# Scaling a residual copy on another engine, and loading a recurrent stage in smaller pieces

### What is the reference?

```python
xp = layer_norm(x_prompt, ln_in_g, ln_in_b)     # x0, kept for the residual
...
h = x * (1 + sc_m) + sh_m
proj = h @ w_in                                  # split over three mixers A, B, C
...
bconv, new_bconv = causal_dwconv(bqkv, b_conv_c, b_conv_w)
bq, bk, bv = jnp.split(jax.nn.silu(bconv), 3, axis=-1)
ob, new_ssm = gated_delta(bq, bk, bv, gdec, beta, b_ssm_c, CHUNK)   # B: state carried from chunk to chunk
oc = sb_prompt(cq, ck, cv)                       # C: stick-breaking attention over all keys
...
x = layer_norm(ALPHA * x + g_m * mix, ln1_g, ln1_b)
```

### Which lines change?

The two passes over `x0T` move from GpSimd, between two groups of the front stage, to the end of VectorE's program in that stage. In the delta stage, from tile 6 on the features come in three pieces of 128 KB, the second and third issued when the first and second product of the round (`Y_done`) are finished; the keys and the values come in 16 pieces of 128 KB each, one of either in each round, behind its last but one and its last product.

```diff
-            def scale_x0():
-                pool.wait_ge(s["x0_kept"], 2 * (XT - HALO_TILE))
-                wide = lambda name: param(K, name).unsqueeze(2).to_broadcast([P, DC, COLS])
-                pool.tensor_tensor(x0T[:], x0T[:], wide("ln_in_g"), ALU.mult)
-                pool.drain()
-                pool.tensor_tensor(x0T[:], x0T[:], wide("ln_in_b"), ALU.add)
...
-                if g == LAST:
-                    scale_x0()
                 store_tokens(g)
...
             dve.drain()
             dve.sem_inc(s["last_kept"], 1)
+            dve.wait_ge(s["x0_kept"], 2 * (XT - HALO_TILE))
+            wide = lambda name: param(K, name).unsqueeze(2).to_broadcast([P, DC, COLS])
+            dve.tensor_tensor(x0T[:], x0T[:], wide("ln_in_g"), ALU.mult)
+            dve.drain()
+            dve.tensor_tensor(x0T[:], x0T[:], wide("ln_in_b"), ALU.add)
...
+            def load_features(n, f0, f1):
+                src = slice(SEQ, SEQ + DEC_T) if sample(n) else slice((n - 1) * P, n * P)
+                m = src.stop - src.start
+                sp.dma_start(chT[:, slot(n), J + f0:J + f1, 0:m], S["convT"][f0:f1, :, src].rearrange("f p t -> p f t")
+                             ).then_inc(loaded[slot(n)], 16)
...
-                sp.dma_start(chT[:, slot(n), J:, 0:m], S["convT"][:, :, src].rearrange("f p t -> p f t")).then_inc(loaded[slot(n)], 16)
+                if n < SLOTS:
+                    load_features(n, 0, 2 * J)
...
-            def load_keys_and_values(g):
...
+            def load_keys(t):
+                sp.dma_start(K["ckT"][:, :, PAD + t * P:PAD + (t + 1) * P], S["ckT"][:, :, t * P:(t + 1) * P].rearrange("a p t -> p a t")
+                             ).then_inc(kv_ahead, 16)
+
+            def load_values(t):
+                sp.dma_start(K["cv_rows"][:, t], S["tok"][PAD + t * P:PAD + (t + 1) * P, 0:C_W]).then_inc(kv_ahead, 16)
...
             for k in range(1, STEPS):
+                ticks = [(k + a, l) for a, l in turns if has(k + a, l)]
                 if SLOTS <= k + 4 < STEPS:
                     load(k + 4)
+                    for i, f0 in enumerate(range(0, 2 * J, 2)):
+                        if i:
+                            sp.wait_ge(s["Y_done"], Y_count[ticks[i - 1]])
+                        load_features(k + 4, f0, f0 + 2)
                 if k == 4:
                     store_sample_states()
-                if k % 2 == 0 and k // 2 in range(1, GROUPS + 1):
-                    if k == 2:
-                        sp.wait_ge(s["kT_blank"], 1)
-                    load_keys_and_values(GROUPS - k // 2)
+                if k == 1:
+                    sp.wait_ge(s["kT_blank"], 1)
+                sp.wait_ge(s["Y_done"], Y_count[ticks[-2]])
+                load_keys(TILES - k)
+                sp.wait_ge(s["Y_done"], Y_count[ticks[-1]])
+                load_values(TILES - k)
             store_states()
```

More of the change, by code:

```diff
@@ L1621, in stage_delta @@
         late = lambda n: n % LATE
-        load_count = lambda n: 16 * sum(3 if q in outputs else 2 for q in range(n % SLOTS, n + 1, SLOTS))
+        load_count = lambda n: 16 * sum((3 if q < SLOTS else 5) - (q not in outputs) for q in range(n % SLOTS, n + 1, SLOTS))
         def at(h):
@@ L1713, in _ @@
             for k in range(1, STEPS):
+                ticks = [(k + a, l) for a, l in turns if has(k + a, l)]
                 if SLOTS <= k + 4 < STEPS:
                     load(k + 4)
+                    for i, f0 in enumerate(range(0, 2 * J, 2)):
+                        if i:
+                            sp.wait_ge(s["Y_done"], Y_count[ticks[i - 1]])
+                        load_features(k + 4, f0, f0 + 2)
                 if k == 4:
                     store_sample_states()
-                if k % 2 == 0 and k // 2 in range(1, GROUPS + 1):
-                    if k == 2:
-                        sp.wait_ge(s["kT_blank"], 1)
-                    load_keys_and_values(GROUPS - k // 2)
+                if k == 1:
[4 more added lines that the diff above has]
+                load_values(TILES - k)
             store_states()
-            sp.wait_ge(kv_ahead, 16 * 2 * GROUPS)
+            sp.wait_ge(kv_ahead, 16 * 2 * TILES)
             sp.wait_ge(s["state_stored"], 64)
```

### What did one profiled run look like?

One profiled execution on the slowest core, in us unless ns is written; L12 is line 12 of the kernel. 1 busy time (PEld: TensorE's weight loads), 2 busy tenths in 40 slices (PEclk: granted clock), 3 DMA queues, 4 the chain that ended last, 5 costly groups with the idle time before them and its releaser, 6 DMA issues. The chain is left out here.

```text
span 1192.3 us, 34602 instructions; the slowest of 8 cores (1175.9 to 1192.3 us)
## 1 busy us (share of the span) xinstructions
PE 1026.4 (86%) x14654; PEld 896.3 (75%) x14654; DVE 682.9 (57%) x1420; ACT 484.4 (41%) x1098; POOL 284.3 (24%) x509
## 2 busy tenths in 40 slices
PE   3689999996999566898988899986698989999995
PEld 2567878776999545787877788874366889999994
DVE  2577584854833453565545566644865567777343
ACT  0336263561324231243434443433356465555332
POOL 0010110103010263556345545522200050000000
PEclk9689999988999875899989999998998989999998
DMA  8677868642345202102021100001921425655532
GB/s 262 212 232 212 256 212 247 193 160 90 92 149 156 56 4 71 52 4 69 18 66 52 32 25 23 4 3 37 267 75 54 132 84 174 177 162 174 162 107 40
DMA packets 68825, 136.99 MB, mean 115 GB/s; under 512 B 11552, under 2 KB 36960, under 8 KB 68672
## 3 DMA queue, kind: packets, MB, share of 16 engines
q1 hardware_dynamic: 65344, 123.83, 35.6%
q10 hardware_dynamic: 2336, 8.46, 2.5%
q0 software_dynamic: 992, 2.50, 0.6%
HBM read 120.92 MB, written 13.95 MB: 113 GB/s over the span
## 5 line engine op out<-in xcount | busy, mean ns | idle before, releaser
L432 PE MATMUL ps_feature<-hT_high,w_in_high 128*128 128x512 f32 (+2 forms) x440 | 153.2, 348 | 7.9 <-DVE hT_low L644 4.2
L433 PE MATMUL ps_feature<-hT_low,w_in_high 128*128 128x512 f32 (+2 forms) x440 | 150.5, 342 | 0.0
L434 PE MATMUL ps_feature<-hT_high,w_in_low 128*128 128x512 f32 (+2 forms) x440 | 149.8, 341 | 0.0
L2706 DVE TENSOR_TENSOR own_w_low<-const_ring,own_w_high 128x1024 fp32r<-128x1024 f32 x74 | 90.9, 1229 | 71.3 <-ACT own_w_high L2630 71.3
L2550 PE MATMUL ps_own<-own_in_high,own_w_high 128*128 128x290 f32 (+1 forms) x416 | 126.1, 303 | 3.4 <-DVE own_in_low L2762 3.3
L1774 POOL TENSOR_TENSOR d_minus_L<-d_matrices,delta_level_T 128x384 f32<-128x384 f32 x100 | 98.0, 1001 | 125.5 <-DVE d_matrices L2333 125.5
L2551 PE MATMUL ps_own<-own_in_low,own_w_high 128*128 128x290 f32 (+1 forms) x416 | 123.4, 297 | 0.0
L2552 PE MATMUL ps_own<-own_in_high,own_w_low 128*128 128x290 f32 (+1 forms) x416 | 122.9, 296 | 0.0
L2630 ACT ACTIVATE own_w_high<-const_ring 128x1024 fp32r<-128x1024 f32 x74 | 78.4, 1061 | 92.2 <-PE ps_own L2552 52.1
L432 PEld LDWEIGHTS ps_feature<-hT_high,w_in_high 128*128 128x128 f32 x440 | 84.9, 193 | 18.6 <-issue 6.1
L513 ACT ACTIVATE w_in_high<-w_in_ring 128x1024 fp32r<-128x1024 f32 (+2 forms) x57 | 56.4, 998 | 92.0 <-PE ps_token L452 46.6
(11 more groups left out here) (398 smaller groups left out, 2483.2 us busy)
## 6 DMA issues: line engine op xcount, KB each, us to landing
const_ring<-in_w_ada SPq DMA_DIRECT2D x48, 512.0 KB, 7.1
w_in_ring<-in_w_in SPq DMA_DIRECT2D x45, 512.0 KB, 5.3
const_ring<-in_w_gate SPq DMA_DIRECT2D x22, 512.0 KB, 3.6
const_ring<-in_w_up SPq DMA_DIRECT2D x22, 512.0 KB, 3.7
const_ring<-in_w_down SPq DMA_DIRECT2D x22, 512.0 KB, 3.7
x_tile<-in_x_prompt ACTq DMA_DIRECT2D x16, 512.0 KB, 5.1
d_convT<-scratch_convT SPq DMA_DIRECT2D x16, 384.0 KB, 3.3
scratch_convT<-conv_sum SPq DMA_DIRECT2D x18, 256.0 KB, 2.3
```

The lines of the kernel that those rows point to most:

```text
L432: pe.matmul(out, high[:, cols], h_high, start=(k == 0), stop=False)
L433: pe.matmul(out, high[:, cols], h_low, start=False, stop=False)
L434: last = pe.matmul(out, low[:, cols], h_high, start=False, stop=(k == DC - 1))
L2706: dve.tensor_tensor(w_low[:, u % SPLIT], w[:, u % RAW], w_high[:, u % SPLIT].bitcast(F32), ALU.subtract).then_inc(s["low_ready"], 1)
```

### How long did it take before?

| what | value |
|---|---|
| time, median of 3 runs | 1194.82 us (1191.2 to 1195.47) |
| profiled execution, its own time | 1194.29 us |
| its span, slowest core | 1192.3 us (others from 1175.9) |
| TensorE busy (PE) / weight loads (PEld) | 86% / 75% |
| VectorE / ScalarE / GpSimd busy | 57% / 41% / 24% |
| mean DMA rate | 115 GB/s |

### Faster or slower?

The kernel now needs 0.89% less time.

The changed kernel takes 1183.78 us (median of 4 runs, 1179.36 to 1237.33) against 1195.14 us of the kernel before, run with it. The ratio is 0.9911, with a 95% interval of 0.9887 to 0.9936, so it is faster by some 11 us. (The run of 1237.33 us had one die at a granted clock of 0.84 to 0.85; it is in the median and not in the ratio.) The profiled execution took 1179.36 us, its span is 1177.5 us on the slowest core (1192.3 before); the median span of the cores fell from 1189.3 to 1173.5 us.

A forecast was written before the change was run, and what follows sets the result against it. The prediction took what TensorE waits for as the limit where the change acts, not transfers or TensorE's peak. It summed 1194.8 - 7 (front gap) + 3 (front end) - 8 (delta stage) = 1183 us, range 1175 to 1193 us.

The forecast's parts named there:

- Gap in the front stage: Front stage: with the x0T scaling off GpSimd, TensorE's unit starts some 6.5 us sooner; 7 us won in all.
- The step that held: Front stage: VectorE's two weight splits, stretched while GpSimd scales x0T, fall to 1.22 us, losing about 4.0 and 3.2 us.
- The step that missed: Front stage: TensorE idles less before its unit, so some slow matmuls just behind the gap, 0.42 us each, go too.
- End of the front stage: Front stage's end: two scaling passes on VectorE, about 2.75 us each, add about 3 us ahead of the barrier.
- Delta stage: Delta stage: of 4.2 us in each of four rounds with a key and value burst, half is saved, 8 us.
- The step that failed: Delta stage: pieces behind the products keep the clock up in most burst rounds, for a little traffic in every round.
- The other side: Delta stage: small transfers drop the clock in four more rounds at 4.2 us, old ones save nothing: 1208 us; slower 0.07.

### Why was the prediction right, and where it was not?

**The sum.** 1183 us was forecast from 1194.8 us, with 7 us won at the gap in the front stage, 3 us lost at that stage's end and 8 us won in the delta stage. Measured were 1183.78 us, ratio 0.9911 (0.9887 to 0.9936), and in the two traces 7.3 us, 3.5 us and 8.6 us (the same on all cores, by medians of the cores, and by their means).

**Main cause.** It is the delta stage. The new loads alone gave a ratio of 0.9916 (0.9877 to 0.9954), the moved scaling alone 0.9982 (0.9929 to 1.0034). In the delta stage the keys and values no longer come as two loads of 512 KB in each of four rounds, and TensorE no longer waits so long for its own instructions: such waits (over 0.8 us, ending 1.2 to 1.6 us behind a fetch of 16 KB on its instruction queue, counted away from the stage's first and last 35 us) fell from 12.3 to 5.5 us per core, and those of over 2 us from 17 on all cores together to none. With the new loads in place, copies of the same 1 MB inside DRAM in the same four rounds brought them back (12.8 us per core, 21 over 2 us) and made the stage 380.8 us long, as long as before (380.1), though they wrote nothing to SBUF (their first burst fell later in the stage than the old one, so the match is not exact). The ratio went to 0.9995 (0.9974 to 1.0017). So data transfers, or the memory behind them, hold the fetch up; that it had been asked for earlier and stood in a queue is argued, since the trace records when a fetch starts and not when it is asked for.

**Gap in the front stage: right, one step missed.** The step that held was that VectorE's splits of weights are stretched only while GpSimd works on the residual copy. They fell from 5.26 and 4.44 us to 1.22 us, and 7.3 us went on all 8 cores. The rows before even show how: 5.26 us is GpSimd's 4.04 us plus the 1.22 us that the split takes alone. The Trainium skill (SBUF — State Buffer, section "SBUF: two separate sides") says that GpSimd and VectorE's instructions with two SBUF inputs share a pair of ports as an exclusive lock; the rows agree with a full wait. The page gives the pair to whichever instruction starts first; here VectorE's was recorded 0.13 us ahead of GpSimd's and was the one that waited, so the recorded starts do not tell who holds it. The step that missed: that TensorE's slow products behind the gap would partly go. They did not; TensorE still ran at 0.42 us a product for 3.0 to 6.1 us on the 8 cores (3.2 to 6.1 before). The start itself came 7.3 us sooner, not 6.5. That is what the two splits lose, 4.0 and 3.2 us, and by luck it made up for the missing part.

**End of the front stage: right, mis-sized by 0.5 us.** A pass of the scaling takes VectorE 2.56 us, not 2.75. But the old stage ended earlier than assumed: its last store, that of the conv buffer, landed at 405.2 us and not at 406 us. The next stage begins 3.2 us behind the last work now, and by that too the old end was near 408.5 - 3.2 = 405.3 us.

**Delta stage: right in size, wrong in its mechanism.** The step that failed was that pieces issued behind the products keep TensorE's clock up. The forecast saw that most of what a round with a burst takes longer is waiting, and gave no cause for the waiting; it is the late fetches. With the same pieces all issued at the round's start the stage took 369.9 us, and with the features whole at the round's start 370.9 us, no longer than with everything behind products (371.5 us; 367.8 us with the loads alone). The placing and the cutting of the features are worth nothing that these runs show; breaking up the keys and values is. They alone, back in bursts, made the stage 374.7 us, about half way back; that the rest needs the 384 KB of features issued ahead of them, as before, is argued. Nor is the clock the larger part: TensorE's busy time fell by 1.5 us, its idle time by 7.1 us. The falls of the clock at long waits behind a fetch, 14 on all cores before, did stop, but time at the lower clock in the whole stage fell only from 67.4 to 61.4 us per core. The forecast took half of the difference between burst rounds and the others over four rounds (8 us); that this met 8.6 us was luck, an estimate that came out well and no proof of its reason.

**The other side.** Small transfers in every round might have dropped the clock in more rounds than the bursts did. Three rounds of the changed kernel in the middle of the stage took 18.1 to 19.1 us with the clock at 1.00, against 19.1 to 23.9 us before.

### What carries over to other kernels?

TensorE's program is data too: where it issues many small products, its instructions come as DMA transfers like the tensors. Here it paid to spread a load that is not urgent over the rounds rather than issue it as one megabyte, though the average DMA share of the stage was only 13 to 14%. Look for waits that the profile gives no releaser for, and see whether an instruction fetch ended just ahead of them. And work given to GpSimd "for free" was not free here while VectorE had two-input instructions to do: see whether their duration there is the sum of both.

### What did the runs show that was not expected?

A late fetch can cost twice. In the middle of the delta stage of the kernel before, 17 waits behind a fetch were over 2 us long (up to 5.2 us). With 14 of them the granted clock went to the lower level, during the wait or within 0.5 us of its end, for 5.1 us on average; with the 37 shorter ones it never did. With the added copies inside DRAM it did so with 19 of the 21 long waits and with 2 of the 35 shorter ones.

A fetch itself is not slow under load: its record is 1.1 us long in the median, on the kernel before as on the changed one, and 1.8 us at most. It starts late. In the kernel before, the fetches ahead of the 17 long waits began 6.8 us behind the previous one in the median, those with no wait behind them 4.5 us. In the 3 us ahead of such a late fetch the DMA engines were busy for two thirds of the time or more, in all 17 cases; ahead of the fetches with no wait they mostly stood idle.
